# Value half of a memory projection moved from a norm's gap into the first steps of the cross attention

## What was changed

The key half of the memory projection stays in the gap. The value half, 8 pieces, goes into steps 0 to 7 of the attention, through one PSUM bank. The barrier behind the query tiles goes; the key turns come after the first query tile and inside the second, into four PSUM banks. The sample rows' tile moves from place 0 to place 12 of 17. VectorE's first two splits of the output weights move into steps 5 and 9. The spread of the norm's sums follows directly on the sums.

```diff
@@ -58,6 +58,8 @@
 
 def unit_of(v):
 
+    if V_XQ + 2 <= v < V_XO:
+        return v + U_MEM + 4 - V_XQ - 2
     return v if v < V_XQ + 2 else v + U_XQ - V_XQ
 
 
@@ -68,13 +70,15 @@
     return FFO_SPLIT[(v - V_FFO) % 3] if v >= V_FFO else 8
 
 
-N_IN, N_BR, N_OUT, N_MEMKV, N_XQ, N_XO, N_FFI, N_FFO = 13, 24, 8, 8, 4, 8, 44, 8
+N_IN, N_BR, N_OUT, N_MEMKV, N_XQ, N_XO, N_FFI, N_FFO = 13, 24, 8, 4, 4, 8, 44, 8
+N_MV = 4
 G_IN = 0
 G_BR = G_IN + N_IN
 G_OUT = G_BR + N_BR
 G_MEM = G_OUT + N_OUT
 G_XQ = G_MEM + N_MEMKV
-G_XO = G_XQ + N_XQ
+G_MV = G_XQ + N_XQ
+G_XO = G_MV + N_MV
 G_FFI = G_XO + N_XO
 G_FFO = G_FFI + N_FFI
 TILES = G_FFO + N_FFO
@@ -118,7 +122,7 @@
 
 
 
-X_TILES = ((None, 4),) + tuple((h, i) for h in range(4) for i in range(4))
+X_TILES = tuple((h, i) for h in range(3) for i in range(4)) + ((None, 4),) + tuple((3, i) for i in range(4))
 N_XT = len(X_TILES)
 N_XTURN = 8 + N_XT
 GROUP = 32
@@ -438,7 +442,7 @@
         late_stored = [sem(f"late_stored{i}") for i in range(4)]
 
         sums_put = sem("sums_put")
-        NBAR = 3
+        NBAR = 2
 
         def phase_end(eng, l, k):
 
@@ -645,10 +649,12 @@
                     unit("w_out", 0, 8, P * j, split(V_OUT + j))
                 for j in range(2):
                     unit("w_xq", 0, 8, P * j, split(V_XQ + j))
-                for j in range(8):
+                for j in range(4):
                     unit("w_xkv", 0, 8, P * j, tiles(G_MEM + 2 * (j // 2) + 2))
                 for j in range(2, 4):
                     unit("w_xq", 0, 8, P * j, split(V_XQ + j))
+                for j in range(4):
+                    unit("w_xkv", 0, 8, P * (4 + j), tiles(G_MV + 2 * (j // 2) + 2))
                 for j in range(8):
                     unit("w_xo", 0, 4, P * j, split(V_XO + j))
                 for j in range(11):
@@ -764,7 +770,7 @@
                 ins.then_inc(tile_done, 1)
 
             def dense_split(l, g, q, v, rhs, first=True, last=True, it=0, per=0, per_v=None, need=None, exact=False,
-                            rot=4, ready=None):
+                            rot=4, ready=None, middle=None):
 
 
                 pe.wait_ge(split_done, l * SPLITS + v + 2 + it * (per if per_v is None else per_v))
@@ -772,6 +778,8 @@
                     freed(l, g + 4 - rot, it, per)
                 kn = depth_of(v)
                 for k in range(kn):
+                    if middle is not None and k == kn // 2:
+                        middle()
                     if need is not None and k % 2 == 0:
                         pe.wait_ge(x_split, l * X_SPLITS + need + k // 2 + 1)
                     if ready is not None:
@@ -1358,7 +1366,7 @@
                 pe.wait_ge(mem_ready, (l + 1) * KM)
                 norm_added(l, 1)
 
-                for s in range(4):
+                for s in range(2):
                     for u in range(2):
                         use_slot(l, U_MEM + 2 * s + u)
                     for t in range(2):
@@ -1369,29 +1377,56 @@
                                 ins = mm(PS[:, 2 + n % 4, u * P:(u + 1) * P], MNT[:, k, t * P:(t + 1) * P],
                                          ring[:, (U_MEM + 2 * s + u) % RING, k, :], start=(k == 0), stop=(k == 7))
                         ins.then_inc(tile_done, 1)
-                        if n == 4:
-                            sums_spread(l, 2)
-                    if s == 1:
-                        group_sums(l, 2, 0)
-                        group_sums(l, 2, KM // 2)
-                for n in range(N_XQ):
-                    dense_split(l, G_XQ + n, n % 4, V_XQ + n, lambda k: (XH[:, k, :], hTR[:, k, :]), rot=3,
-                                need=18 if n == 0 else None)
-                phase_end(pe, l, 2)
-                pe.wait_ge(xa_loaded, (l + 1) * 32)
-
-                for j in range(8):
-                    grp, h = divmod(j, 4)
-                    if j >= 2:
-                        pe.wait_ge(xa_put, l * N_XTURN + j - 1)
-                    for t in range(2):
-                        src = MKV[:, t, h * P:(h + 1) * P] if grp == 0 else CKT[:, t, h * P:(h + 1) * P]
-                        ins = tr(PS[:, 4 + j % 2, t * P:(t + 1) * P], src, ident)
-                    ins.then_inc(xa_turned, 1)
+                group_sums(l, 2, 0)
+                group_sums(l, 2, KM // 2)
+                sums_spread(l, 2)
+
+                def x_normed(k):
+                    return XH[:, k, :], hTR[:, k, :]
+
+                def key_turns(grp):
+
+                    if grp == 0:
+                        pe.wait_ge(tile_freed_act, l * TILES + G_XQ - 1 + 5)
+                    else:
+                        pe.wait_ge(xa_loaded, (l + 1) * 32)
+                    for h in range(4):
+                        if grp == 1:
+                            pe.wait_ge(xa_put, l * N_XTURN + h + 1)
+                        for t in range(2):
+                            src = MKV[:, t, h * P:(h + 1) * P] if grp == 0 else CKT[:, t, h * P:(h + 1) * P]
+                            ins = tr(PS[:, 4 + h, t * P:(t + 1) * P], src, ident)
+                        ins.then_inc(xa_turned, 1)
+
+                def memory_values(i):
+
+                    n, u = divmod(i, 2)
+                    s, t = 2 + n // 2, n % 2
+                    use_slot(l, U_MEM + 2 + 2 * s + u)
+                    if u == 0:
+                        pe.wait_ge(tile_freed_act, l * TILES + G_MV + n - 1 + 5)
+                    if i == 0:
+                        pe.wait_ge(tile_freed_dve, l * TILES + G_MV - 1 + 5)
+                    for k in range(8):
+                        ins = mm(PS[:, 7, u * P:(u + 1) * P], MNT[:, k, t * P:(t + 1) * P],
+                                 ring[:, (U_MEM + 2 + 2 * s + u) % RING, k, :], start=(k == 0), stop=(k == 7))
+                    if u == 1:
+                        ins.then_inc(tile_done, 1)
+
+                dense_split(l, G_XQ, 0, V_XQ, x_normed, rot=3, need=18)
+                key_turns(0)
+                dense_split(l, G_XQ + 1, 1, V_XQ + 1, x_normed, rot=3, middle=lambda: key_turns(1))
                 pe.wait_ge(xa_put, l * N_XTURN + 8)
+                for n in range(2, N_XQ):
+                    dense_split(l, G_XQ + n, n, V_XQ + n, x_normed, rot=3)
 
                 def x_scores(k):
                     h, i = X_TILES[k]
+                    if i == 0:
+                        pe.wait_ge(tile_freed_act, l * TILES + G_XQ + h + 5)
+                        pe.wait_ge(tile_freed_dve, l * TILES + G_XQ + h + 5)
+                    if k == 2:
+                        pe.wait_ge(tile_freed_act, l * TILES + G_XQ + 1 + 5)
                     if k >= 3:
                         pe.wait_ge(xa_exp, l * N_XT + k - 2)
                     if i == 4:
@@ -1420,7 +1455,9 @@
                         ins.then_inc(xa_out, 1)
                         return
                     if i == 0 and h >= 2:
-                        pe.wait_ge(xa_evac, l * 5 + h)
+                        pe.wait_ge(xa_evac, l * 5 + h - 1)
+                    if i == 0:
+                        pe.wait_ge(tile_freed_act, l * TILES + G_MV + h // 2 * 2 + 1 + 5)
                     for t in range(2):
                         ins = mm(PS[:, x_bank(h), i * P:(i + 1) * P], MKV[:, t, 512 + h * P:512 + (h + 1) * P],
                                  XPT[:, k % 2, t * P:(t + 1) * P], start=(t == 0), stop=(t == 1))
@@ -1430,10 +1467,13 @@
                 for k in range(N_XT + 3):
                     if k < N_XT:
                         x_scores(k)
+                    if k < 2 * N_MV:
+                        memory_values(k)
                     if 2 <= k <= N_XT + 1:
                         x_turn(k - 2)
                     if k >= 3:
                         x_values(k - 3)
+                pe.wait_ge(xa_evac, l * 5 + 4)
                 for n in range(N_XO):
                     dense_split(l, G_XO + n, n % 3, V_XO + n, lambda k: (OXH[:, k, :], OXL[:, k, :]), rot=3,
                                 ready=(xa_evac, l * 5 + 1) if n == 0 else None)
@@ -1900,22 +1940,25 @@
                     if a in (3, 5, 7):
                         mem_put(a // 2)
                 norm_rstd(l, 2)
-                for n in range(4, N_MEMKV):
-                    mem_put(n)
                 for n in range(N_XQ):
                     tile(l, G_XQ + n)
-                    f(half(QX[:, n, :], 0), PS[:, 2 * (n % 4), 0:HT], ACT.Copy, scale=X_DIM ** -0.5) \
+                    f(half(QX[:, n, :], 0), PS[:, 2 * n, 0:HT], ACT.Copy, scale=X_DIM ** -0.5) \
                         .then_inc(tile_freed_act, 1)
-                phase_end(act, l, 2)
-                for j in range(8):
-                    act.wait_ge(xa_turned, l * N_XTURN + j + 1)
-                    copy(MKT[:, j // 4, j % 4, :], PS[:, 4 + j % 2, 0:N_MEM]).then_inc(xa_put, 1)
+                    if n == 0:
+                        for j in range(8):
+                            act.wait_ge(xa_turned, l * N_XTURN + j + 1)
```

(25 more changed lines are left out.)

## What the kernel has to compute

```python
def _memory_kv(mem, g, w_xkv):
    m = _rmsnorm(mem, g) @ w_xkv
    mk, mv = jnp.split(m, 2, axis=-1)
    ...
def _cross_attention(h, mem_k, mem_v, w_xq, w_xo):
    q = (h @ w_xq).reshape(b, t, XATTN_HEADS, XATTN_HEAD_DIM)
    s = jnp.einsum('bqhd,bkhd->bhqk', q, mem_k).astype(jnp.float32) * XATTN_HEAD_DIM ** -0.5
    p = jax.nn.softmax(s, axis=-1)
    o = jnp.einsum('bhqk,bkhd->bqhd', p.astype(mem_v.dtype), mem_v).reshape(b, t, XATTN_W)
    return o @ w_xo
def _layer(x, past, mem_k, mem_v, l, mw, ow):
    y, new_state = _mixer_sublayer(_rmsnorm(x, norm_mix_pre), past, l, mw)
    x = x + _rmsnorm(y, norm_mix_post)
    x = x + _rmsnorm(_cross_attention(_rmsnorm(x, norm_x_pre), mem_k, mem_v, w_xq, w_xo), norm_x_post)
    ...
```

## Baseline

| | before |
|---|---|
| median of 3 runs | 2757.85 us (2756.89 to 2759.51) |
| the profiled execution | 2756.27 us, span 2754.5 us |
| TensorE busy | 2670.7 us, 97% |
| VectorE busy | 1679.7 us, 61% |
| ScalarE busy | 742.0 us, 27% |
| granted TensorE clock, mean | 0.994 |
| HBM traffic over the span | 104 GB/s |

### Its profile

The page is one execution under the profiler, slowest core; times in us unless marked ns, Lnnn a source line. Parts: engine busy times, 40 slices in busy tenths (PEclk is TensorE's granted clock), DMA queues, the critical chain, the costliest instruction groups (busy, mean ns, idle before and its releaser), DMA issues.

```text
span 2754.5 us, 63305 instructions
## 1 busy us (share of the span) xinstructions
PE 2670.7 (97%) x26600; PEld 2516.8 (91%) x26600; DVE 1679.7 (61%) x3077; ACT 742.0 (27%) x1741; POOL 223.4 (8%) x389
## 2 busy tenths in 40 slices
PE   8999999999999899999999999999999998999998
PEld 7888889999999789999988888899999987999998
DVE  6645655666766576664485455466667657666634
ACT  2243343333332420000123433433333325100001
POOL 2111121000000100000002111211100000000000
PEclk9999999999999999999999999999999999999999
DMA  5544435222353223232335434532214531223231
GB/s 165 150 128 145 144 77 165 75 75 67 106 170 108 74 68 92 85 90 85 88 98 176 139 106 142 132 105 80 74 55 142 143 114 56 85 85 92 81 92 61
DMA packets 411787, 290.29 MB, mean 105 GB/s; under 512 B 21056, under 2 KB 377872, under 8 KB 411376
## 3 DMA queue, kind: packets, MB, share of 16 engines
q1 hardware_dynamic: 390320, 228.69, 29.5%
q0 software_dynamic: 21184, 57.55, 6.5%
HBM read 232.17 MB, written 54.04 MB: 104 GB/s over the span
## 4 chain that ended last, share of the span: by engine, by line
PE 84%; DVE 9%; DVEq 3%; ACT 2%; issue 1%; ACTq 0%; DMA 0%; SPq 0%
PE PS L784 41%; PE PS L880 11%; PE PS L1227 9%; PE PS L1160 7%; ACT U L1489 1%; PE PS L1201 1%; PE PS L1369 1%; PE PS L805 1%; PE PS L907 1%; PE PS L927 1%; DVE WLO L2031 1%; PE PS L1085 1%; PE PS L971 1%; PE PS L1305 1%; PE PS L1117 1%
## 5 line engine op out<-in xcount | busy, mean ns | idle before, releaser
L784 PE MATMUL PS<-U_r,WHI 128*128 128x272 f32 x3008 | 533.7, 288 | 5.0 <-DVE hT_r L2000 1.8
L2021 DVE CAST WHI<-ring 128x1024 fp32r<-128x1024 f32 (+2 forms) x262 | 175.4, 669 | 458.7 <-PE PS L784 351.6
L1492 ACT COPY U<-PS 128x272 f32<-128x272 f32 (+7 forms) x714 | 258.5, 386 | 687.7 <-PE PS L1227 139.8
L784 PEld LDWEIGHTS PS<-U_r,WHI 128*128 128x128 f32 x3008 | 436.0, 188 | 7.5 <-DVE hT_r L2000 2.3
L784 PE MATMUL PS<-brT_r,WHI 128*128 128x272 f32 x1920 | 397.8, 288 | 2.4 <-ACTq L1530 1.4
L784 PE MATMUL PS<-U_r,WLO 128*128 128x272 f32 x1728 | 355.7, 287 | 0.0
L784 PE MATMUL PS<-hT_r,WHI 128*128 128x272 f32 x1600 | 330.2, 288 | 0.0
L2031 DVE TENSOR_TENSOR WLO<-ring,WHI 128x1024 fp32r<-128x1024 f32 (+2 forms) x262 | 308.3, 1177 | 21.9 <-issue 2.2
L784 PE MATMUL PS<-brT_r,WLO 128*128 128x272 f32 x1536 | 317.8, 288 | 0.0
L784 PEld LDWEIGHTS PS<-brT_r,WHI 128*128 128x128 f32 x1920 | 301.3, 188 | 4.7 <-ACTq L1530 2.4
L784 PEld LDWEIGHTS PS<-U_r,WLO 128*128 128x128 f32 x1728 | 269.9, 188 | 0.0
(11 more groups left out here) (356 smaller groups left out, 4007.0 us busy)
## 6 DMA issues: line engine op xcount, KB each, us to landing
ring<-in_w_in_dram SPq DMA_DIRECT2D x126, 512.0 KB, 4.2
ring<-in_w_ffn_in_dram SPq DMA_DIRECT2D x88, 512.0 KB, 3.8
U<-proj_scratch SPq DMA_DIRECT2D x72, 272.0 KB, 3.8
ring<-in_w_ffn_out_dram SPq DMA_DIRECT2D x32, 448.0 KB, 3.5
proj_scratch<-U POOLq DMA_DIRECT2D x104, 136.0 KB, 2.2
ring<-in_w_branch_dram SPq DMA_DIRECT2D x48, 256.0 KB, 3.2
gate_scratch<-U POOLq DMA_DIRECT2D x88, 136.0 KB, 3.2
U<-gate_scratch SPq DMA_DIRECT2D x44, 272.0 KB, 3.1
```

The lines of the kernel that those rows point to most:

```text
L784: ins = mm(PS[:, 2 * q + h, 0:HT], w, half(x, h), start=(first and k == 0 and n == 0), stop=(last and k == kn - 1 and n == len(terms) - 1))
L1492: return act.copy(out, in_)
L2021: copy(hi, src)
```

## Forecast, written ahead of the run

The prediction took the gap to be bounded by the norm's chain, not TensorE. Per layer + 11.6 + 1.6 - 2.9 - 2.7 = + 7.6 us, two layers + 15 us: 2773 us, range 2763 to 2783.

## Timing with the edit

Change in run time: +0.4%.

The changed kernel takes 2768.77 us, median of 5 runs (2766.43 to 2770.64), beside 2757.85 us for the kernel before in the same comparison. The ratio is 1.004, 95% interval 1.0029 to 1.0051: slower by 10.9 us. The profiled execution took 2769.86 us, its span is 2768.1 us.

The account below looks back on a forecast made before the run.

Parts of the forecast that it names:

- The gap: Between output projection and query tiles: first query tile ends about 2.9 us earlier; about 11.6 us becomes idle TensorE.
- The turns: Key turns between last query matmul and first scores: 4.5 us before, 1.8 us inside the tiles, so 2.7 us saved.
- Steps 0 to 7: First eight attention steps: 14.45 us moved matmuls plus 8.3 us own work make 22.8 us, 11.6 more.
- The sample tile: Decode tile, moved behind the first eight attention steps: adds about 1.6 us there per layer.
- The clock: Emptied norm gap: granted clock may drop as in the next norm's gap (0.77), costing about 0.5 us a layer.
- The other side: Attention steps hide nearly all moved matmuls, leaving 5.6 us a layer of gain, about 2749 us; faster given 0.06.

## Looking back

### Why the prediction was right on the direction and near in size, and missed two small terms

The kernel became 10.9 us slower (2757.85 to 2768.77 us); forecast were 15 us, to 2773 us, with a range from 2763 to 2783 us.

**The main cause.** Half of the memory projection, 14.45 us of TensorE in each layer, was moved out of a gap that became only 2.69 us shorter without it, because VectorE's norm chain then sets its length, into attention steps with little idle TensorE time (busy 9.98 of 11.00 us around them before). Steps 0 to 7, the first eight of the attention's 20 pipeline steps, grew from 11.18 to 22.65 us a layer. With only the value half put back in the gap and all other parts of the change kept, the steps took 10.28 us and the kernel 2749.16 us, 19.6 us less than the changed kernel. With seven eighths of the moved matmuls left out, but their waits and copies kept, the steps took 12.85 us and the kernel 2750.35 us.

**The gap: + 11.6 us idle, 2.9 us gained.** The gain held; the idle time was put too high. Forecast was that the spread of the norm's sums, which had stood behind 32 value records, comes 2.9 us earlier and that the rest of the removed time turns into waits. The first query tile ended 2.69 us earlier. TensorE's waits in the gap grew from 0.92 to 9.17 us, 5.50 us of it for the first of VectorE's four splits and 1.80 us for the last. Of the remaining time about 2.4 us went into twelve groups of two query records that started 0.45 us apart instead of 0.25, at the lower clock. The freed time could not be used, because the chain behind the spread (root on ScalarE, then 3.58 us of VectorE for each pair of blocks) does not get shorter. The early spread alone is not what gains: with the values put back behind it the gap took 38.56 us, beside 38.86 us before, as TensorE was busy 20.94 of 21.00 us there.

**The turns: 2.7 us gained.** This held. From the end of the first query tile to the first scores of the attention 22.68 us became 19.77 us, 2.91 less. The variant with the values in the gap shows the same 19.77 us, so this gain belongs to the turns inside the tiles and the barrier taken out, and not to the move.

**Steps 0 to 7: + 11.6 us.** This held, at + 11.47 us. A step under the moved pieces lasts 2.88 us: 1.78 us moved piece and 1.10 us of scores, turn and values, with no wait. Forecast were the pieces' 14.45 us plus 8.3 us of TensorE's own work, 22.8 us; measured were 14.42 us, start to start, and 8.23 us of all else. The Trainium skill, page "FP8 and Floating Point Precision", section "TensorE Precision Notes", says that true float32 takes four passes through the array; for 128 columns at 2.4 GHz that gives an estimate of 0.213 us a matmul. The trace agrees to 6%: 14.45 us for 64 of them is 0.226 us each.

**The sample tile: + 1.6 us in steps 8 to 19.** This step failed. Those steps took 17.19 us before and 17.21 us after. Forecast was that the sample rows' tile, which moved among them, lengthens them by its extra matmuls. Overlooked was that the first head's evacuation on VectorE left them, to a step that a moved piece fills. With that evacuation put one step later, back behind the pieces, the same stretch took 18.49 us in both layers: 1.28 us came back. So the two about cancel, and nothing in the forecast had foreseen that. The sample tile at its old place beside the moved pieces was not tried, so its own price stays an estimate. Without this term the sum is 6.0 us a layer, beside 5.89 and 6.18 us in the two layers.

**The clock: 0.5 us a layer.** This step failed too. The drop came as forecast: TensorE was busy 1.19 of 7.40 us behind the spread, and in the next 6.60 us the granted clock was 0.53, close to the lower of the two levels, 1.2 GHz; with the values in the gap it was 1.00 throughout. The Trainium skill, page "TensorE: Matmul & The Clock Gate", section "What's actually happening", has the array throttled by default and released by activity; the trace agrees in that the drop follows the idle stretch. But it cost nothing that the rows show. In the slow stretch two records started 0.45 us after the two before them, and 0.25 us later on; six such groups are 2.7 us, less than the 3.58 us that VectorE needs for the next split. At the last split TensorE, at full clock again, waited 1.80 us. In the second layer only the first split's six groups started 0.45 us apart, and the gap to the end of the first query tile took 36.18 us, beside 36.17 us in the first.

**The other side.** Faster to about 2749 us was forecast if the steps hid nearly all the moved matmuls. They did not: the steps grew by 11.47 us, though the sample tile left them as well, and beside the variant with the values in the gap, which has it at the same place, by 12.37 us of 14.45 us. That variant took 2749.16 us, but by not moving the values. The two gains named, 2.9 and 2.7 us a layer, would make 2746.7 us if all were hidden; 2749 us leaves about 1 us a layer unhidden.

### What to carry to other kernels

Work that fills a gap is free only as far as another engine sets the gap's length: with the 14.45 us of values in it the gap took 38.56 us, without them 36.17 us, so taking them out won 2.39 us. Before moving such work, look for the waits at its new place, since there it costs about what it lasts less those waits (12.37 us here). A change of several parts is worth splitting: here all the rest gained 89.91 - 85.79 = 4.12 us in the first layer, and the move lost 95.80 - 85.79 = 10.01 us of it again. A task of a second engine that delays a pipeline may cost nothing in a step that the first engine fills for long: VectorE's first evacuation, put one step behind the last moved piece, cost 1.28 us a layer.

### What the runs showed of the hardware

The granted clock fell to 0.53 after a stretch with TensorE busy 1.19 of 7.40 us, and was 1.00 again in the stretch from 878.00. The lower clock lengthened nothing here, although the records ran 0.45 instead of 0.25 us apart: each group of six took 2.7 us, and VectorE delivered the next operand 3.58 us after the last. A plain float32 matmul of 128 columns took 0.226 us, in two records.
